# The triangular solve of a chunked recurrence: two heads, or two chunks, in one matmul of 128 columns

**Trace summary.** How to read it: one execution, slowest core, us unless ns; L and a number is a source line. 1 busy time by engine, 2 the same in 40 slices (tenths; PEclk the granted TensorE clock), 3 DMA queues, 4 the chain that set the end, 5 groups by cost and what they waited for, 6 DMA issues and landing times.

```text
span 2148.3 us, 39019 instructions
## 1 busy us (share of the span) xinstructions
PE 2111.2 (98%) x13570; PEld 1799.1 (84%) x13570; DVE 1515.4 (71%) x2383; ACT 1146.8 (53%) x1953; POOL 367.1 (17%) x462
## 2 busy tenths in 40 slices
PE   8999999999999999999999999999999999899998
PEld 7888888888888788888888988888888787768887
DVE  6666976667667966667667757667766797677666
ACT  5455755446446754555446446446545564355455
POOL 1111211112111211112111002111111212301111
PEclk9999999999999999999999999999999999999999
DMA  7655435555656345546556555565555452035553
GB/s 253 199 181 185 146 120 201 197 189 174 202 179 194 117 149 194 195 166 206 195 182 228 188 177 166 184 195 205 203 201 180 151 185 94 14 109 200 199 180 131
DMA packets 104401, 376.70 MB, mean 175 GB/s; under 512 B 11764, under 2 KB 12276, under 8 KB 104180
## 3 DMA queue, kind: packets, MB, share of 16 engines
q1 hardware_dynamic: 104308, 375.42, 52.2%
HBM read 373.29 MB, written 1.05 MB: 174 GB/s over the span
## 4 chain that ended last, share of the span: by engine, by line
PE 87%; DVE 7%; ACT 4%; issue 1%; POOL 1%; DMA 1%; SPq 0%; DVEq 0%; POOLq 0%; ACTq 0%
PE bank L951 27%; PE bank L955 14%; PE bank L190 13%; PE bank L191 13%; PE bank L192 13%; DVE w_lo L184 2%; ACT act L480 1%; PE bank L1234 1%; DVE act L591 1%; ACT w_hi L177 0%; PE bank L2238 0%; PE bank L2228 0%; PE bank L2221 0%; PE bank L390 0%; DVE x L576 0%
## 5 line engine op out<-in xcount | busy, mean ns | idle before, releaser
L951 PE MATMUL bank<-act,w_hi 128*128 128x512 f32 x2816 | 704.3, 392 | 2.6 <-DVE act L591 1.5
L951 PEld LDWEIGHTS bank<-act,w_hi 128*128 128x128 f32 x2816 | 514.7, 188 | 106.0 <-DVE act L591 4.2
L804 DVE TENSOR_TENSOR w_lo<-raw,w_hi 128x1024 fp32r<-128x1024 f32 x432 | 502.8, 1219 | 4.3 <-issue 1.0
L795 ACT ACTIVATE w_hi<-raw 128x1024 fp32r<-128x1024 f32 x432 | 424.9, 1050 | 2.3
L955 PEld LDWEIGHTS bank<-act,w_lo 128*128 128x128 f32 x2816 | 384.0, 190 | 27.7
L955 PE MATMUL bank<-act,w_lo 128*128 128x256 f32 x2816 | 392.5, 282 | 0.0
L904 DVE TENSOR_TENSOR work<-bank,work 128x256 f32<-128x256 f32 x176 | 74.7, 425 | 376.4 <-ACT work L825 376.4
L184 DVE TENSOR_TENSOR w_lo<-raw,w_hi 128x1024 fp32r<-128x1024 f32 x248 | 294.6, 1219 | 52.5 <-ACT w_hi L177 52.1
L865 POOL TENSOR_TENSOR work<-work,rb 128x256 f32<-128x256 f32 x176 | 130.0, 739 | 1035.2 <-DVE work L898 1033.5
L190 PE MATMUL bank<-w_hi,g_hi 128*128 128x512 f32 x704 | 277.3, 394 | 1.0 <-DVE w_lo L184 0.9
L191 PE MATMUL bank<-w_lo,g_hi 128*128 128x512 f32 x704 | 275.9, 392 | 0.0
(11 more groups left out here) (291 smaller groups left out, 2210.4 us busy)
## 6 DMA issues: line engine op xcount, KB each, us to landing
raw<-w_dram SPq DMA_DIRECT2D x680, 512.0 KB, 4.4
work<-rows_dram SPq DMA_DIRECT2D x13, 512.0 KB, 6.3
work<-rrows_dram SPq DMA_DIRECT2D x5, 512.0 KB, 4.5
x<-x_dram SPq DMA_DIRECT2D x2, 512.0 KB, 3.8
out<-x SPq DMA_DIRECT2D x4, 256.0 KB, 2.0
work<-work SPq DMA_DIRECT2D x2, 504.0 KB
work<-g_dram SPq DMA_DIRECT2D x1, 640.0 KB, 10.1
work<-dist_dram SPq DMA_DIRECT2D x2, 256.0 KB, 5.0
```

What stands on the lines that cost most here:

```text
L795: nc.scalar.activation(c.w_hi[:, n % RING, :], c.raw[:, n % RING, :], ACT.Copy).then_inc(c.hi_ready, 1)
L804: nc.vector.tensor_tensor(c.w_lo[:, n % RING, :], c.raw[:, n % RING, :], c.w_hi[:, n % RING, :].bitcast(F32), ALU.subtract).then_inc(c.lo_ ...
L951: nc.tensor.matmul(bank[:, :], c.w_hi[:, slot(m), k * P:(k + 1) * P], c.act[:, k, :, :], start=k == 0, stop=False)
```

**Old kernel.**

| | us |
|---|---|
| median of 3 runs (2149.77 to 2151.74) | 2150.77 |
| the profiled execution's own time | 2150.07 |
| its span | 2148.3 |
| solve of t = 0, from its first L2221 to its first L2303 | 1805.4 to 1830.7 |
| solve of t = 1, the same | 1850.3 to 1879.1 |

**Reference program.**

```
def step(state, inp):
    r_t, w_t, k_t, v_t, a_t, b_t = inp
    sa = jnp.einsum('bhij,bhj->bhi', state, a_t)
    state = (state * w_t[:, :, None, :] + sa[..., None] * b_t[:, :, None, :]
             + v_t[..., None] * k_t[:, :, None, :])
    y_t = jnp.einsum('bhij,bhj->bhi', state, r_t)
```

**Change tried.** Both products of a level become eight matmuls of 64 rows and 128 columns of the array, with 64 moving columns. In the first, the stationary operand is both heads of a pair (128 columns of `low_part`) and the moving one the right columns of both heads: of the 2x2 blocks that come out, only those of a head with itself are read. In the second, the stationary operand is both chunks of a head (128 columns of `X.t`), the moving one `p1` of both chunks, and only the blocks of a chunk with itself are read. The blocks that mix two heads or two chunks are computed and left. The copy of the first product is now two instructions on 64 partitions (own blocks of e = 0, then of e = 1), the add to M four instructions on 64 partitions instead of two on 128.

```
     def first_product(level, half):
         X = R.solver[half]
-        for q, e, ch in quarters(((0, 0), (1, 1), (1, 0), (0, 1))):
-            cols, tok = slice((2 * q + e) * CHUNK, (2 * q + e + 1) * CHUNK), chunks[ch]
-            last = nc.tensor.matmul(p_bank[half][ch][head_rows[e], q * HC:(q + 1) * HC], X.low_part[tok, cols],
-                                    right_columns(X.m[tok, cols], level), start=True, stop=True)
+        for q in range(4):
+            cols = slice(q * P, (q + 1) * P)
+            for ch, tok in enumerate(chunks):
+                last = nc.tensor.matmul(p_bank[half][ch][:, q * CHUNK:(q + 1) * CHUNK], X.low_part[tok, cols],
+                                        right_columns(X.m[tok, cols], level), start=True, stop=True)
         last.then_inc(s["p1_bank"].sem, 1)
...
     def second_product(half):
         X = R.solver[half]
-        for q, e, ch in quarters(((0, 0), (1, 1), (0, 1), (1, 0))):
-            rows, tok = head_rows[e], chunks[ch]
-            left = X.t[rows, q * P + ch * CHUNK:q * P + (ch + 1) * CHUNK]
-            right = X.p1[rows, ch * P + q * HC:ch * P + (q + 1) * HC]
-            last = nc.tensor.matmul(m_bank[half][e][tok, q * HC:(q + 1) * HC], left, right, start=True, stop=True)
+        for q in range(4):
+            for e, rows in enumerate(head_rows):
+                right = X.p1[rows, 0:S].rearrange("p (c q n) -> p c q n", c=2, n=HC)[:, :, q, :]
+                last = nc.tensor.matmul(m_bank[half][e][:, q * CHUNK:(q + 1) * CHUNK], X.t[rows, q * P:(q + 1) * P],
+                                        right, start=True, stop=True)
         last.then_inc(s["m_bank"].sem, 1)
...
         act.wait_ge(*at("p1_bank", step + 1))
-        nc.scalar.activation(X.p1[:, 0:S].rearrange("p (c n) -> p c n", c=2), p_both[half][:, :, 0:P],
-                             ACT.Copy).then_inc(s["p1_made"].sem, 1)
+        for e, rows in enumerate(head_rows):
+            own = p_both[half][rows, :, 0:S].rearrange("p c (q e n) -> p c q e n", e=2, n=HC)[:, :, :, e, :]
+            last = nc.scalar.activation(X.p1[rows, 0:S].rearrange("p (c q n) -> p c q n", c=2, n=HC), own, ACT.Copy)
+        last.then_inc(s["p1_made"].sem, 1)
...
                     m = pairs(X.m)[:, :, e, :].rearrange("p q (g s b) -> p q g s b", s=2, b=2 << level)[:, :, :, 1, :]
-                    new = m_bank[half][e][:, 0:P].rearrange("p (q g b) -> p q g b", q=4, b=2 << level)
-                    last = nc.vector.tensor_tensor(m, m, new, ALU.add)
+                    new = m_bank[half][e][:, 0:S].rearrange("p (q c g b) -> p q c g b", q=4, c=2, b=2 << level)
+                    for ch, tok in enumerate(chunks):
+                        last = nc.vector.tensor_tensor(m[tok], m[tok], new[tok, :, ch, :, :], ALU.add)
                 last.then_inc(s["m_made"].sem, 1)
```

**Predicted.** PE, busy for 98% of the span, was taken to bound the kernel. Growth of 7.1 (t = 0) and 5.8 (t = 1), 12.9 less 1.2 for stalls, gave 11.7: 2150.8 + 11.7 = 2162.5 us, range 2155 to 2168.

**After the run.** Slower: a run takes 0.58% more time than it did.

Six runs of each kernel: 2163.32 us after the change (2163.01 to 2163.64), 2151.26 before (2149.77 to 2153.04), ratio 1.0058, 95% interval [1.0047, 1.0069]. The change costs 12.1 us of the median. The forecast was 2162.5, range 2155 to 2168.

The account below looks back on a forecast made before the run.

Parts of the forecast that it names:

- a round of 0.11 us set by the load: Both products: two 128-column loads side by side take 0.111 us, covering the matmuls; eight rounds 0.89 instead of 0.46.
- The rival by the count of entries: Both products: each entry has a floor, so halving entries gives 0.22 us instead of 0.46; whole 2144.6; chance 0.05.
- the one without overlap: Both products: load and matmul don't overlap, a round is 0.111 + 0.055; +16 us, whole 2178; chance 0.05.
- the rule of the Trainium skill that stood beside the first: Both products: some 60 cycles for each matmul; 16 entries fewer at 25 ns would save 0.4 us a product.
- A product's end: From a first product's last load to the transposes' first: 0.17 for the array change plus 0.03 for longer streaming.
- Second products at t = 0: Half 0 takes 0.89, half 1 0.98 with a new array change before the values: 1.87 against 1.11, +0.76.
- the longer copy was held to be covered by the transposes: Second products, t = 1: ScalarE's copy grows 0.28 but delays half 1 only 0 to 0.1; the pair grows 0.53.
- VectorE: Add to M in four instructions: +0.4, to 0.88; hidden except before the final product, 2.1 us after half 0 starts.
- Values to first product: At levels 2 and 4 the half 0 first product pays an array change of 0.17 after the values: +0.68.
- Level 0: Both first products wait 0.4 each for VectorE's masks, which hides their +0.37; cost 0, at most 0.1.
- Stalls: Breaks inside TensorE's products that no semaphore explains; half the instructions should remove some: 1.2 us returned, bounds 0 and 2.5.
- first products, levels 1 to 4, without stalls: Each first product, first load to the transposes' first load, grows from 0.61 to 0.98, +0.37.

Follow-up runs that it names:

- the two runs that separate load from moving columns: Changed kernel with 32 moving columns instead of 64 in both products: 2198.9 us; kernel before with 64 instead of 32: 2149.6 us.
- the place-by-place order: Changed kernel with each product's matmuls reordered, all four of rows 0 to 63, then all four of rows 64 to 127: 2190.4 us.

**Why the prediction was right.**

**The step that carries it, a round of 0.11 us set by the load, held.** Eight rounds in 0.78 + one, in every kernel with 128 loaded columns at full clock; and the two runs that separate load from moving columns say that it is the load. The rival by the count of entries would have needed under 0.06, the one without overlap 0.17. By the rule of the Trainium skill that stood beside the first ("TensorEngine Tiling (Array Packing)", section "Instruction Overhead") 16 entries of 25 ns would take 0.40 us, an estimate; they took 0.89.

**A product's end was short by 0.06.** I added 0.20 from last load to the transposes' first; it is 0.26 (1.04 - 0.78). The last matmul starts 0.056 after its load, not 0.03. Over 16 first and 10 second products, 1.5 us.

**Second products at t = 0:** 1.93 for 1.87, the same 0.06.

**At t = 1** a step failed: the longer copy was held to be covered by the transposes, so that ScalarE's line would cost at most 0.1 beyond TensorE's growth. The two products took 1.27 + 1.07 = 2.34 where 1.87 was meant, and 2.81 at the level with the squares in ScalarE's queue. Half 1 started 0.38 late. From the first load of the transposes to the start of their copies it is now 1.09 us (1881.69 to 1882.78) where it was 0.69 (1871.37 to 1872.06): +0.17 because the copy of the first product starts behind the values' copy, +0.41 because it takes longer, less the 0.18 that ScalarE had to spare. The price itself, +0.28 by an overlap of two 128-partition copies, was part of the miss: on different partitions the second starts 0.39 after the first, not 0.28. That the place in ScalarE's queue and the split carry the wait fits the run with one copy of 128 partitions, where the pair is back at 1.94.

**VectorE:** +0.4 was the forecast, with a distance of 0.20; it was 0.30, so four adds take 1.17 instead of 0.88. As said, only the final product waits for the adds: 2.45 for 2.1, +0.35 in each solve.

**Values to first product:** +0.17 at two levels of each solve, as forecast (1.08 for 0.91).

**Level 0** was held to be hidden, at most 0.1. From its first load to its first second product it grew by 0.35 at t = 0 and 0.18 at t = 1. The path is one that I had not followed: GpSimd starts its mask at the end of half 0's first product, VectorE's addition of the identity for half 1 (L2382, now L2385) ends 0.54 to 0.55 us after that mask ends wherever the mask runs beside it, and half 1's first product waits for the addition. The addition at t = 0, before, then after:
```profile
1806.95 1.08 DVE L2382 TENSOR_TENSOR work<-work,const 128x512 f32<-128x512 f32 x1
```
```profile
1806.48 1.66 DVE L2385 TENSOR_TENSOR work<-work,const 128x512 f32<-128x512 f32 x1
```
The mask ends at 1807.48 before and 1807.59 after, the addition at 1808.03 and 1808.13, and so it is at t = 1 (1852.59 and 1853.13, 1859.21 and 1859.75). Counted from the first product's first load, the mask starts 0.36 later than before at t = 0. Where no mask had started before it, the addition takes 0.69 (1803.83 before, 1803.36 after).

**Stalls:** I returned 1.2 of 2.5, from the idle time of the matmuls. By stage length they were larger. Five first products of before took 1.00, 1.13, 1.30, 1.37 and 1.34 us where the others took 0.60 to 0.64: 3.0 us, and all of it came back.

**The sum.** By parts, in us of both solves, forecast and measured:

| | forecast | measured |
|---|---|---|
| first products, levels 1 to 4, without stalls | 5.9 | 6.9 |
| second products, t = 0 | 3.8 | 4.2 |
| second products, t = 1 | 2.5 | 4.1 |
| values to first product | 0.7 | 0.7 |
| level 0 | 0 | 0.5 |
| stalls returned | -1.2 | -3.0 |
| together | 11.7 | 13.4 |

The rows of growth were 3.5 us too small, and the one for stalls 1.8 too small the other way. That the sum came out within 2 us is therefore luck in part: two errors of opposite sign. The median moved by 12.1, nearer to my number than the trace is, by the scatter of the runs (the profiled execution of before, 2150.07, was 1.2 below the median of six). What carries the forecast, the round set by the load, was right on its own evidence.

**What to carry to other kernels.**

Packing two small matmuls into one of twice the loaded columns pays only where the count of instructions limits; read it from the trace: distance of two loads in one quadrant against the number of columns loaded and moved. Where, as here, one load goes with few moving columns, the load sets the time, and merging the stationary side doubles it while half the array's work is thrown away; moving 64 columns instead of 32 under the same load was free. And a solve that is all small matmuls stands near two other edges: the clock, and the arrival of its own instructions, so a freed wait may come back as a break with no releaser.

**What I had not expected of the hardware.**

- The granted clock fell from 1.00 to 0.50 in the middle of a busy TensorE (10.47 of 11 us) when the matmuls of one product or of both moved 32 columns in each 0.11 us instead of 64; the solves took 26 and 34 us more than the changed kernel's. It fell again with 64 columns in the place-by-place order. The kernel before moves 32, but with four quadrants at work, and keeps 1.00.
- Instructions arrive as 16 KB packets, one for about 250 of TensorE's entries, 3.3 us apart at the least, and in solves of 50 to 64 entries a us TensorE has breaks of 0.2 to 1.4 us, 253 entries or a multiple apart.
- Instructions of VectorE on alternating partition halves start 0.29 to 0.30 us apart, on the same half 0.205; ScalarE's two 64-partition copies take 0.77, two of 128 partitions 0.66.
- In a product written place by place, TensorE uses both places for only part of the entries (1.53 us instead of 1.04).
